# Tile 2's value rows all placed in the gather stage, and tile 3's gates made four slots at a time

## The chip, the cores and the metric

The kernel runs on one core of a Trainium2 chip. The metric is the device time of one execution in microseconds (us); lower is better.

## The reference

Two layers of a diffusion backbone over 512 latent tokens of width 1024 (and 256 context tokens, which only layer 0 needs). Layer 0 mixes tokens by neighbourhood attention, layer 1 by a Fourier transform. After each mixer comes the part that matters here, a PEER layer: each token picks experts and adds up single-neuron experts, in float32.

```python
def block(xt):                                  # 128 tokens
    q = (xt @ w_query).reshape(t, 8, 2, 128)    # 8 heads, two halves
    s = einsum('thpk,pek->thpe', q, sub_keys)   # 128 scores in each half
    s_a, i_a = top_k(s[:, :, 0], 16); s_b, i_b = top_k(s[:, :, 1], 16)
    top_s, pos = top_k(all 256 sums of s_a and s_b, 16)
    idx = the expert of each                    # one of 16384
    g = softmax(top_s)
    act = gelu(einsum('thkd,td->thk', u_tab[idx], xt))
    return einsum('thk,thkd->td', g * act, v_tab[idx])
```

So a token needs 8 x 16 = 128 rows of `u_tab` and, with the weight g * act, 128 rows of `v_tab`, each of 1024 floats.

## The kernel before

The 512 tokens are four tiles of 128, one token to a partition. An *item* is a head of a tile (32 in a layer); a *slot* is one of its 16 chosen experts, so a layer has 512 slots, numbered s = 16 * n + k for item n and slot k. The list `ORDER` fixes the order of the items: items 0 to 23 are tiles 0, 2 and 1 mixed (the *gather stage*), items 24 to 31 are tile 3. `N1` is 24.

**u rows.** In each slot GpSimd (POOL) issues an indirect DMA (line 642, 128 rows of 4 KB, 512 KB in all) into one of a ring of buffers (`U_SLOT`), and VectorE (DVE) multiplies it with the tokens and sums (`dot`, line 1530). Beside that VectorE picks the experts of items two ahead (`PICKS`, the four functions from `halves` to `other_choose`).

**v rows: three ways.** Tiles 0 and 1 don't gather them: their weights are spread into two matrices `w_sp` (128 keys x 128 keys x 128 tokens each), and the whole table `peer_v` is read once by SyncE in 128 blocks of 512 KB and multiplied on TensorE (PE, line 1084). This is the *dense stage*. The matrix of tile 0 is made in the gather stage (the first build), that of tile 1 after the last dot of the gather stage (the *second build*): two groups of four tokens in each of 16 slots from (24, 2) to (25, 1). VectorE makes the left one-hots (`one_hots`, lines 1642 and 1645), ScalarE (ACT) the right ones (`one_hots_1`, lines 1276 and 1279) and copies the product out of PSUM (`keep_1`, line 1283), TensorE multiplies them (`spread_1`, line 1031). The dense blocks start when the last product is made, because they are read into the same buffers as the one-hots.

Tile 2's v rows are gathered by POOL and added on TensorE: ScalarE makes a diagonal matrix of the row's weight (`make_diag`), and `add_row` (line 1011) multiplies it with the row into two PSUM banks. Three buffers take turns. `V_AT` places heads 0 to 5: head h begins five slots into the item after the next, one row in every second slot, in all slots 53 to 307. The 32 rows of heads 6 and 7 stand beside the second build: `LATE_AT` puts two of them into each of its 16 slots, `FETCH_AT` their transfers (three of them in slots 376 to 378, the others in the build), with four buffers of which one is the third buffer of the u ring, so that the first 18 u rows of tile 3 have two.

Tile 3's v rows are gathered by POOL and added by VectorE (`add_row` of the vector engine, line 1662). They run one item behind: in item n the row of slot k - 4 of item n - 1 stands beside the dot of slot k for k from 4 to 15, and the last four rows of that item follow in a bunch. Items 25 to 32 hold them, and 20 of the 128 rows stand behind the last dot. The buffers are three for u and three for v, and four for each from item 28 on. The gates of an item are made at once when its 16 dots are done: one GELU on ScalarE (`gelu`, line 1218), then `weights` on VectorE in slot 3 of the next item.

Each engine and each issuing queue works through its list in order. A wait for a buffer on POOL holds back every transfer behind it, of u rows and v rows alike.

Of the kernel before, what the change touches and what calls it, by code (L numbers as in the profile page):

```python
# [30 lines left out]
PH = 8  # L31
# [13 lines left out]
ORDER = [(0, 0), (0, 1), (2, 0), (0, 2), (2, 1), (0, 3), (0, 4), (2, 2), (0, 5), (0, 6), (2, 3), (0, 7),  # L45
         (1, 0), (2, 4), (1, 1), (1, 2), (2, 5), (1, 3), (1, 4), (2, 6), (1, 5), (2, 7), (1, 6), (1, 7)]
# [26 lines left out]
for _j in range(2 * TOPK):  # L73
    _at = N1 * TOPK + 2 + _j // 2
    LATE_AT.setdefault((_at // TOPK, _at % TOPK), []).append(Z_LATE + _j)
    _at = _at - 1 if _j >= 4 else (N1 * TOPK + 1 if _j == 3 else N1 * TOPK - 8 + _j)
    FETCH_AT.setdefault((_at // TOPK, _at % TOPK), []).append(Z_LATE + _j)
NGRP = P // 4
W0_AT = {}
# [10 lines left out]
def slots():  # L90

    u_slot, u_nth, u_prev, used, last = [], [], [], [0] * 9, [None] * 9
    for s in range(NROW):
        if s < APART:
            c = (0, 1, 2, 3, 7, 8)[s % 6]
        elif s < N1 * TOPK:
            c = (4, 5, 0, 1, 2, 3)[(s - APART) % 6]
        elif s < N1 * TOPK + 18:
            c = s % 2
        elif s < N4 * TOPK:  # L100
            c = (s - N1 * TOPK) % 3
        else:
            c = (0, 1, 2, 6)[s % 4]
# [11 lines left out]
def value_slots():  # L115

    v_slot, v_nth, v_prev, used, last = [], [], [], [0] * 5, [None] * 5
# [14 lines left out]
U2_LAST = max(s for s in range(N1 * TOPK) if U_SLOT[s] == 2)  # L132
U2_AGAIN = min(s for s in range(N1 * TOPK, NROW) if U_SLOT[s] == 2)
V4_FIRST = min(z for z in range(HK) if V_SLOT[z] == 4)
V4_LAST = max(z for z in range(HK) if V_SLOT[z] == 4)
# [47 lines left out]
def build(nc, x, cT, ctx_in, normT, w_mod, bmodT, w_qkv, w_o, bias_in, w_fno, w_query, keysT,  # L183
          peer_u0, peer_u1, peer_v0, peer_v1, norm_fin, dft_ch, dft_pos, ident_in, iota_in, out):
    peer_u, peer_v = [peer_u0, peer_u1], [peer_v0, peer_v1]
    with ExitStack() as ctx:
# [73 lines left out]
        v_row = [modb[:, GM, :], r3[:, 4096:5120], r3[:, 5120:6144], r2[:, 0:1024], r3[:, 2048:3072]]  # L260
# [14 lines left out]
        diag_late = keys[:, 0, :, :]  # L275
# [78 lines left out]
        v_in = [sem(f"v_in{i}") for i in range(5)]  # L354
# [86 lines left out]
        def diag_of(z):  # L441
            return diag[:, z % 4, :] if z < Z_LATE else diag_late[:, z % 2, :]
# [161 lines left out]
        def _(pool):  # L604
# [35 lines left out]
            for L in range(DEPTH):  # L640
# [5 lines left out]
                def u_row_of(n, k):  # L646
# [6 lines left out]
                    if s == U2_AGAIN:  # L653
                        pool.wait_ge(v_pe, HK * L + V4_LAST + 1)
# [6 lines left out]
                def v_row_of(t, z):  # L661
# [3 lines left out]
                    if zz == V4_FIRST:  # L665
                        pool.wait_ge(u_free, NROW * L + U2_LAST + 1)
# [23 lines left out]
        def _(pe):  # L690
# [4 lines left out]
            for L in range(DEPTH):  # L695
# [348 lines left out]
                for n in range(N1 + 3):  # L1044
# [13 lines left out]
                    for k in range(TOPK):  # L1058
# [15 lines left out]
                        for z in LATE_AT.get((n, k), []):  # L1074
                            add_row(z)
# [15 lines left out]
        def _(act):  # L1091
            act.wait_ge(s_small, 16 * NSMALL)
            act.activation(silu[:], craw[:], ACT.Silu).then_inc(s_silu, 1)
            for L in range(DEPTH):
# [228 lines left out]
                for n in range(NITEM + 1):  # L1323
                    for k in range(TOPK):
                        if k == 0 and n and ORDER[n - 1][0] >= 2:
                            gelu(n - 1)
                        if k == 8 and n < NITEM and ORDER[n][0] >= 2:
# [545 lines left out]
```

## Time and profile before

| | |
|---|---|
| median of 3 runs | 3346.67 us (3343.37 to 3350.12) |
| the profiled execution, its own time | 3352.93 us |
| its span | 3351.1 us |
| mean granted TensorE clock | 0.889 of 2.4 GHz |
| busy share PE, DVE, ACT, POOL | 74%, 74%, 25%, 51% |
| moved from memory | 1040 MB, 311 GB/s over the span |

The two layers have the same stages. Of layer 0 the gather stage ends at 1286 us, the second build at 1377 us, the dense blocks at 1838 us and tile 3 at 1885 us; of layer 1 the same four ends are at 2743, 2833, 3281 and 3339 us.

### The profile page before, as it was taken

To read this page: it belongs to the slowest core of one execution; us is meant where nothing else is said; L and a number is where in the kernel's file an instruction comes from. 1 tells how busy PE (TensorE), PEld (TensorE's weight loads), DVE (VectorE), ACT (ScalarE), POOL (GpSimd) and SP (SyncE) were. 2 spreads that over 40 slices of the span, in tenths; PEclk is the share of its full clock that TensorE was granted. 3 is DMA by queue.
4 is the path that set the end of the run, shared out by engine and by line. 5 is a ranking of instruction groups with operands and counts; after the bars stand their busy time and mean duration, and the time that the engine had idled before them with its cause. 6 is when DMAs were issued, how large, how long until landed. Compare 5 with 4: busy or idle time off the path is not lost.

```text
span 3351.1 us, 26993 instructions
## 1 busy us (share of the span) xinstructions
PE 2489.7 (74%) x7540; PEld 1272.8 (38%) x7540; DVE 2472.4 (74%) x5343; ACT 853.4 (25%) x2014; POOL 1716.6 (51%) x1659
## 2 busy tenths in 40 slices
PE   8999998476555536999998397575655249999991
PEld 3546674232222224444443243232222225444440
DVE  2564346978989997766666739889899986766767
ACT  2003342111126675300000212110166655000000
POOL 0001123767777765544555206767777745445454
PEclk9999998798888857999999699798887559999996
DMA  8672005899999997999999537999999978999997
GB/s 316 242 253 86 23 26 202 295 361 369 377 343 376 385 314 259 339 387 379 397 404 408 176 113 273 351 358 390 357 385 376 320 273 292 391 381 397 396 401 292
DMA packets 295942, 1044.13 MB, mean 312 GB/s; under 512 B 30336, under 2 KB 30720, under 8 KB 295424
## 3 DMA queue, kind: packets, MB, share of 16 engines
q0 software_dynamic: 231744, 847.35, 68.0%
q1 hardware_dynamic: 64064, 195.21, 15.2%
q8 instruction: 57, 0.93, 0.1%
q14 instruction: 77, 0.63, 0.1%
HBM read 1040.34 MB, written 2.10 MB: 311 GB/s over the span
## 4 chain that ended last, share of the span: by engine, by line
DMA 27%; DVE 24%; PE 23%; POOL 15%; issue 8%; ACT 1%; SPq 0%; DVEq 0%; ACTq 0%; POOLq 0%
DMA r<-peer_u,idx 13%; POOL r L642 11%; DMA r<-peer_v,idx 10%; DVE r L1530 9%; POOL modb L642 5%; PE ps L1011 4%; DVE modb L1530 3%; PE ps L856 3%; PE ps L788 2%; PE ps L798 2%; DVE ps L1662 2%; DMA modb<-peer_v,idx 2%; PE ps L878 2%; PE ps L806 2%; PE ps L941 2%
## 5 line engine op out<-in xcount | busy, mean ns | idle before, releaser
L642 POOL DMA_INDIRECT r<-peer_u,idx x788 | 858.4, 1089 | 614.6 <-DVE r L1530 235.0
L1530 DVE CUSTOM_DVE_ANT_0 r<-r 128x1024 f32<-128x1024 f32 x524 | 632.8, 1224 | 245.5 <-DMA r<-peer_u,idx 241.9
L642 POOL DMA_INDIRECT r<-peer_v,idx x360 | 377.3, 1048 | 333.3 <-DVE ps L1662 210.9
L1084 PE MATMUL ps<-r 128*128 128x512 f32 x1152 | 507.0, 595 | 9.3 <-DMA r<-peer_v 9.3
L1011 PE MATMUL ps<-r 128*128 128x512 f32 x512 | 284.0, 685 | 199.4 <-DMA r<-peer_v,idx 168.2
L1084 PE MATMUL ps<-modb,r 128*128 128x512 f32 x896 | 395.4, 593 | 3.8 <-DMA modb<-peer_v 3.7
L1530 DVE CUSTOM_DVE_ANT_0 r<-r,ps 128x1024 f32<-128x1024 f32 x264 | 314.2, 1216 | 57.9 <-DMA r<-peer_u,idx 55.1
L1084 PEld LDWEIGHTS ps<-r 128*128 128x128 f32 x1152 | 219.3, 191 | 288.6 <-issue 273.4
L1662 DVE SCALAR_TENSOR_TENSOR ps<-r,ps 128x1024 f32<-128x1024 f32 x182 | 234.4, 1288 | 105.5 <-DMA r<-peer_v,idx 99.0
L642 POOL DMA_INDIRECT modb<-peer_u,idx x236 | 250.2, 1060 | 90.1 <-issue 59.3
L1021 PE MATMUL ps<-r 128*128 128x128 f32 x512 | 104.4, 370 | 229.7 <-ACT r L1258 229.6
L1011 PE MATMUL ps<-modb,r 128*128 128x512 f32 x256 | 138.0, 665 | 166.7 <-DMA modb<-peer_v,idx 150.9
L1084 PEld LDWEIGHTS ps<-modb,r 128*128 128x128 f32 x896 | 169.4, 190 | 221.2 <-issue 207.0
L642 POOL DMA_INDIRECT modb<-peer_v,idx x152 | 163.2, 1074 | 138.8 <-DVE ps L1662 65.7
L878 PE MATMUL ps<-r 128*128 128x512 f32 x512 | 230.4, 604 | 3.8 <-ACT r L1141 2.5
L1011 PEld LDWEIGHTS ps<-r 128*128 128x128 f32 x512 | 97.1, 209 | 349.1 <-issue 296.1
L1218 ACT ACTIVATE r<-r 128x16 f32<-128x16 f32 x16 | 3.4, 215 | 884.4 <-DVE r L1530 884.4
L1530 DVE CUSTOM_DVE_ANT_0 modb<-modb,ps 128x1024 f32<-128x1024 f32 x152 | 181.5, 1218 | 16.2 <-DMA modb<-peer_u,idx 13.9
L1021 PEld LDWEIGHTS ps<-r 128*128 128x128 f32 x512 | 94.4, 271 | 255.5 <-ACT r L1258 240.9
L1253 ACT ACTIVATE r<-iota,r 128x128 f32<-128x128 f32 x512 | 155.6, 387 | 0.0
L878 PEld LDWEIGHTS ps<-r 128*128 128x128 f32 x512 | 98.7, 196 | 123.6 <-issue 123.6
L1011 PEld LDWEIGHTS ps<-modb,r 128*128 128x128 f32 x256 | 47.7, 206 | 243.0 <-issue 202.9
(207 smaller groups left out, 3609.9 us busy)
## 6 DMA issues: line engine op xcount, KB each, us to landing
r<-peer_v SPq DMA_DIRECT2D x144, 512.0 KB, 6.8
modb<-peer_v SPq DMA_DIRECT2D x112, 512.0 KB, 6.8
r<-w_mod POOLq DMA_DIRECT2D x20, 2048.0 KB, 8.7
r<-w_query SPq DMA_DIRECT2D x8, 2048.0 KB, 13.2
r<-peer_u,idx POOLq DMA_INDIRECT x788, 6.6
r<-w_qkv SPq DMA_DIRECT2D x6, 2048.0 KB, 11.5
r<-w_mod SPq DMA_DIRECT2D x4, 2048.0 KB, 16.1
r<-bias_in SPq DMA_DIRECT2D x3, 2048.0 KB, 11.6
```

The costliest lines, as they stand in the source:

```text
L642: pool.indirect_dma_start(out=dst, out_offset=None, in_=table, in_offset=bass.IndirectOffsetOnAxis(ap=idx[:, t, col:col + 1], axis=0)).the ...
L788: ins = pe.matmul(dst[:, 0:width], w[:, k, blk * P:(blk + 1) * P], src[:, k, :], start=(k == 0), stop=(k == KD - 1))
L798: ins = pe.matmul(dst, lhs, w[:, k, :], start=(k == 0), stop=(k == KD - 1))
L806: ins = pe.matmul(dst, w[:, k, blk * P:(blk + 1) * P], hT[:, k, :], start=(k == 0), stop=(k == KD - 1))
L856: ins = pe.matmul(ps[:, OUT_BANK[L][t] + half, :], lhs(k), w_out(half, k), start=(k == 0), stop=(k == KD - 1))
L878: ins = pe.matmul(ps[:, 2, :], hxT[t][:, k, :], wq[:, c4, k, :], start=(k == 0), stop=(k == KD - 1))
L1011: ins = pe.matmul(ps[:, half, :], diag_of(z), v_row[c][:, half * BIG:(half + 1) * BIG], start=(z == 0), stop=(z == HK - 1), skip_group_che ...
L1021: ins = pe.matmul(ps[:, 5 + g % 2, :].rearrange("p (a q) -> p q a", q=4)[:, q, :], ab0[g % 2][:, 1, q, :], ab0[g % 2][:, 0, q, :], start=T ...
L1084: ins = pe.matmul(ps[:, 4 + 2 * i + half, :], w_sp[i][:, a, :], d_row[D_SLOT[a]][:, half * BIG:(half + 1) * BIG], start=(a == 0), stop=(a ...
L1253: ins = act.activation(ab[:, s, q, :], iota128[:], ACT.Abs, scale=-1.0, bias=tr[0][:, s, 4 * g + q:4 * g + q + 1])
L1530: dve.tensor_tensor_reduce(u_row[c], u_row[c], tokens_of(n), 1.0, 0.0, ALU.mult, ALU.add, out).then_inc(u_free, 1)
L1662: dve.scalar_tensor_tensor(acc, v_row[c], gate, acc, ALU.mult, ALU.add).then_inc(v_dve, 1)
```

## The change

`ORDER` is rearranged inside the gather stage, so that tile 2's last head is item 20 and not 21. All 128 of tile 2's rows are placed by `V_AT`: heads 0, 1, 2 and 4 with a row in every third slot, heads 3, 5, 6 and 7 in every second. The slots are 53 to 98, 101 to 146, 149 to 194, 197 to 227, 229 to 274, 277 to 307, 309 to 339 and 341 to 371. `LATE_AT` and `FETCH_AT` are gone, with the fifth v buffer and the waits for it; the u ring has three buffers from item 24 on.

Tile 3's gates are made in groups of four slots: four GELUs of 128 x 4 and four `weights_part` to a head. Its v rows stand at `ADD_AT`, 128 rows spread evenly over slots 404 to 517, six of them behind the last dot (slot 511).

```diff
-ORDER = [(0, 0), (0, 1), (2, 0), (0, 2), (2, 1), (0, 3), (0, 4), (2, 2), (0, 5), (0, 6), (2, 3), (0, 7),
-         (1, 0), (2, 4), (1, 1), (1, 2), (2, 5), (1, 3), (1, 4), (2, 6), (1, 5), (2, 7), (1, 6), (1, 7)]
+ORDER = [(0, 0), (0, 1), (2, 0), (0, 2), (0, 3), (2, 1), (0, 4), (0, 5), (2, 2), (0, 6), (0, 7), (2, 3),
+         (1, 0), (2, 4), (1, 1), (1, 2), (2, 5), (1, 3), (2, 6), (1, 4), (2, 7), (1, 5), (1, 6), (1, 7)]
...
-for _i in range(PH - 2):
+V_STEP = [3, 3, 3, 2, 3, 2, 2, 2]
+for _i in range(PH):
     for _m in range(TOPK):
-        _at = (ITEM[2, _i] + 1) * TOPK + 5 + 2 * _m
+        _at = (ITEM[2, _i] + 1) * TOPK + 5 + V_STEP[_i] * _m
...
-Z_LATE = (PH - 2) * TOPK
-LATE_AT, FETCH_AT = {}, {at: [z] for at, z in V_AT.items()}
...
+GATES = PH + 4 * PH
+ADD_AT = {}
+for _z in range(HK):
+    _at = (N1 + 1) * TOPK + 4 + _z * 114 // HK
+    ADD_AT.setdefault((_at // TOPK, _at % TOPK), []).append(_z)
...
-        elif s < N1 * TOPK + 18:
-            c = s % 2
...
-        if Z_LATE <= z < HK:
-            c = (0, 1, 2, 4)[z % 4]
-        else:
-            c = z % 3 if z < HK + (N4 - 1 - N1) * TOPK else z % 4
+        c = z % 3 if z < HK + (N4 - N1) * TOPK - 8 else z % 4
...
 # POOL
-                        for z in FETCH_AT.get((n, k), []):
-                            v_row_of(2, z)
-                        if n > N1 and k >= 4:
-                            v_row_of(3, (n - N1 - 1) * TOPK + k - 4)
-                    if n > N1:
-                        for k in range(TOPK - 4, TOPK):
-                            v_row_of(3, (n - N1 - 1) * TOPK + k)
+                        if (n, k) in V_AT:
+                            v_row_of(2, V_AT[n, k])
+                        for z in ADD_AT.get((n, k), []):
+                            v_row_of(3, z)
...
 # ScalarE
+                def gelu_part(n, q):
+                    part = gg_pre(n)[:, 4 * q:4 * q + 4]
+                    act.wait_ge(u_free, NROW * L + n * TOPK + 4 * q + 4)
+                    act.activation(part, part, ACT.Gelu).then_inc(gel_ok, 1)
...
+                        if k == 0 and n > N1:
+                            gelu_part(n - 1, 3)
+                        if k == 0 and N1 <= n < NITEM:
+                            gate_exp(n)
+                        if k in (4, 8, 12) and N1 <= n < NITEM:
+                            gelu_part(n, k // 4 - 1)
...
 # VectorE
+                        if k == 2 and n > N1:
+                            weights_part(n - 1, 3)
+                        if k in (6, 10, 14) and N1 <= n < NITEM:
+                            weights_part(n, (k - 6) // 4)
```

## Rows read from the trace of the kernel before

**Rows 1.** Page, part 2: DMA busy tenths in 40 slices of 84 us.

```profile
DMA  8672005899999997999999537999999978999997
```

**Rows 2.** Windows by stage: us; busy us (instructions) of each engine; clock, DMA share, GB/s.

```profile
655.00:1150.00 495.00, 304.43 (x784) 138.03 (x785) 432.92 (x1069) 160.65 (x406) 365.04 (x351) 0.88 0.97 372
1150.00:1284.00 134.00, 31.88 (x126) 26.66 (x124) 129.19 (x332) 84.94 (x217) 84.18 (x78) 0.52 0.88 308
...
2112.00:2608.00 496.00, 313.67 (x795) 142.03 (x795) 435.41 (x1081) 164.00 (x417) 365.37 (x353) 0.87 0.98 374
2608.00:2741.00 133.00, 29.46 (x114) 25.23 (x114) 128.00 (x325) 81.51 (x206) 83.04 (x76) 0.51 0.87 305
2741.00:2833.00 92.00, 87.53 (x377) 54.57 (x377) 63.14 (x178) 57.47 (x143) 48.49 (x45) 0.95 0.79 261
2837.00:3281.00 444.00, 441.28 (x1026) 193.70 (x1024) 302.73 (x515) 20.15 (x33) 222.94 (x208) 1.00 1.01 393
...
3298.00:3340.00 42.00, 0.00 (x0) 0.00 (x0) 34.29 (x29) 2.39 (x6) 16.57 (x18) 0.50 0.70 234
```

**Rows 3.** Windows of 50 us in the gather stage, columns as before (the fifth: POOL).

```profile
2550.00:2600.00 50.00, 33.57 (x93) 15.70 (x92) 44.31 (x111) 35.14 (x95) 38.10 (x40) 0.92 1.03 410
...
2650.00:2700.00 50.00, 10.73 (x41) 9.26 (x42) 49.17 (x127) 32.60 (x83) 34.41 (x30) 0.50 0.88 303
```

**Rows 4.** Windows of line 1530, the dot (two records to one dot).

```profile
2608.00:2741.00 133.00, 88.67 (x152) 0.51 0.87 305
...
2550.00:2600.00 50.00, 30.28 (x53) 0.92 1.03 410
```

**Rows 5.** Windows of line 1011, tile 2's rows on TensorE: PE, then weight loads.

```profile
2608.00:2741.00 133.00, 0.00 (x0) 0.00 (x0) 0.51 0.87 305
2741.00:2833.00 92.00, 56.11 (x120) 21.96 (x120) 0.95 0.79 261
```

**Rows 6.** Waits in the second build of layer 1: us in total, times, longest.

```profile
DVE r L1530 <- DMA r<-peer_u,idx: 27.5, 15, 4.0
POOL r L642 <- PE ps L1011: 18.6, 19, 1.7
```

**Rows 7.** Timeline of the second build of layer 1: start, us, instruction.

```profile
2742.93 1.34 DVE L1645 TENSOR_SCALAR modb<-iota,r 128x128 f32<-128x128 f32 x4
...
2744.32 3.79 PE L1031 MATMUL ps<-modb 128*128 128x128 f32 x16 [2.68 <-DVE modb L1645]
...
2746.75 1.10 DVE L1645 TENSOR_SCALAR r<-iota,r 128x128 f32<-128x128 f32 x4
...
2747.51 1.26 ACT L1276 ACTIVATE r<-iota,r 128x128 f32<-128x128 f32 x4
...
2748.81 0.72 ACT L1279 ACTIVATE r<-r,ones 128x512 f32<-128x512 f32 x1
...
2749.44 0.58 ACT L1283 ACTIVATE r<-ps 128x512 f32<-128x512 f32 x1
...
2797.13 1.95 PE L1031 MATMUL ps<-modb 128*128 128x128 f32 x16
...
2832.83 0.92 SPq L568 DMA_DIRECT2D modb<-peer_v  x2
```

**Rows 8.** Page, part 6: indirect transfers of u rows, us from issue to landing.

```profile
r<-peer_u,idx POOLq DMA_INDIRECT x788, 6.6
```

**Rows 9.** Page, part 5: the GELU of a head; busy us, mean ns.

```profile
L1218 ACT ACTIVATE r<-r 128x16 f32<-128x16 f32 x16 | 3.4, 215 | 884.4 <-DVE r L1530 884.4
```

**Rows 10.** DMA view, 2837 to 3281 us: GB/s in 40 slices of 11 us.

```profile
GB/s 355 400 409 408 375 307 415 408 410 409 405 334 358 327 411 409 410 409 333 389 411 410 409 409 378 366 411 409 409 410 410 376 380 411 412 408 410 396 394 411
```

**Rows 11.** Timeline of the last adds of tile 3, layer 1 (line 1662).

```profile
3295.32 1.29 DVE L1662 SCALAR_TENSOR_TENSOR ps<-r,ps 128x1024 f32<-128x1024 f32 x1
...
3297.86 1.29 DVE L1662 SCALAR_TENSOR_TENSOR ps<-r,ps 128x1024 f32<-128x1024 f32 x1
...
3336.14 1.29 DVE L1662 SCALAR_TENSOR_TENSOR ps<-r,ps 128x1024 f32<-128x1024 f32 x1 [0.84 <-DMA r<-peer_v,idx]
```

More of the change, by code:

```diff
@@ L115, in value_slots @@
 def value_slots():
-    v_slot, v_nth, v_prev, used, last = [], [], [], [0] * 5, [None] * 5
+    v_slot, v_nth, v_prev, used, last = [], [], [], [0] * 4, [None] * 4
     for z in range(2 * HK):
-        if Z_LATE <= z < HK:
-            c = (0, 1, 2, 4)[z % 4]
-        else:
-            c = z % 3 if z < HK + (N4 - 1 - N1) * TOPK else z % 4
+        c = z % 3 if z < HK + (N4 - N1) * TOPK - 8 else z % 4
         v_slot.append(c)
@@ L131 @@
 V_SLOT, V_NTH, V_PREV, V_USES = value_slots()
[L132 to L135, printed above, removed]
 def dense_slots():
@@ L353, in build @@
         u_in = [sem(f"u_in{i}") for i in range(9)]
-        v_in = [sem(f"v_in{i}") for i in range(5)]
+        v_in = [sem(f"v_in{i}") for i in range(4)]
         d_in = [sem(f"d_in{i}") for i in range(5)]
@@ L441, in diag_of @@
         def diag_of(z):
-            return diag[:, z % 4, :] if z < Z_LATE else diag_late[:, z % 2, :]
+            return diag[:, z % 4, :]
         def gg_top(n):
@@ L1324, in _ @@
                     for k in range(TOPK):
-                        if k == 0 and n and ORDER[n - 1][0] >= 2:
+                        if k == 0 and n and ORDER[n - 1][0] == 2:
                             gelu(n - 1)
-                        if k == 8 and n < NITEM and ORDER[n][0] >= 2:
+                        if k == 8 and n < N1 and ORDER[n][0] == 2:
                             gate_exp(n)
+                        if k == 0 and n > N1:
[4 more added lines that the diff above has]
+                            gelu_part(n, k // 4 - 1)
                         if (n, k) == (10, 8):
@@ L1369, in _ @@
                                 keep_1(g)
-                        for z in LATE_AT.get((n, k), []):
-                            make_diag(z)
                     if n == 28:
@@ L1626, in weights @@
                     t, h = ORDER[n]
-                    i = h if t == 2 else PH + h
+                    i = h
                     q = n % 4
-                    dve.wait_ge(gel_ok, 2 * PH * L + i + 1)
+                    dve.wait_ge(gel_ok, GATES * L + i + 1)
                     dve.reciprocal(gate_r[:, q:q + 1], gsum[:, q:q + 1]).then_inc(rec_ok, 1)
@@ L1633, in weights, with weights_part @@
                                              ALU.mult, ALU.mult).then_inc(w_ok, 1)
+                def weights_part(n, part):
+                    h = ORDER[n][1]
+                    q = n % 4
+                    dve.wait_ge(gel_ok, GATES * L + PH + 4 * h + part + 1)
+                    if part == 0:
+                        dve.reciprocal(gate_r[:, q:q + 1], gsum[:, q:q + 1]).then_inc(rec_ok, 1)
+                        dve.wait_ge(rec_ok, 2 * PH * L + PH + h + 1)
+                    pre, top = gg_pre(n)[:, 4 * part:4 * part + 4], gg_top(n)[:, 4 * part:4 * part + 4]
+                    dve.scalar_tensor_tensor(pre, pre, gate_r[:, q:q + 1], top, ALU.mult, ALU.mult).then_inc(w_ok, 1)
                 def one_hots(g):
@@ L1748, in _ @@
                             dot(n, k)
-                        if k == 3 and n and ORDER[n - 1][0] >= 2:
+                        if k == 3 and n and ORDER[n - 1][0] == 2:
                             weights(n - 1)
+                        if k == 2 and n > N1:
+                            weights_part(n - 1, 3)
+                        if k in (6, 10, 14) and N1 <= n < NITEM:
+                            weights_part(n, (k - 6) // 4)
                         each = TOPK // max(len(PICKS.get(n, [])), 1)
@@ L1777, in _ @@
                                 finish(1 + i, i, ps[:, 4 + 2 * i:6 + 2 * i, :].rearrange("p a n -> p (a n)"))
-                        if n > N1 and k >= 4:
-                            if (n, k) == (N1 + 1, 4):
-                                dve.wait_ge(v_pe, HK * L + HK)
-                                finish(0, 2, acc)
-                                dve.wait_ge(y_ok, NT * L + 1)
-                            add_row((n - N1 - 1) * TOPK + k - 4)
-                    if n > N1:
-                        for k in range(TOPK - 4, TOPK):
-                            add_row((n - N1 - 1) * TOPK + k)
+                        if (n, k) == (N1 + 1, 4):
+                            dve.wait_ge(v_pe, HK * L + HK)
+                            finish(0, 2, acc)
+                            dve.wait_ge(y_ok, NT * L + 1)
+                        for z in ADD_AT.get((n, k), []):
+                            add_row(z)
                 dve.wait_ge(v_dve, HK * L + HK)
```

24 lines of the change are left out of this document (5 added, 19 removed).

## The prediction

> **What bounds the kernel now.** I read the page's forty slices first, to see where transfers leave room: the DMA engines are nearly full except in the two mixers, at the seam between gather and dense stage, and at the end of a layer [rows 1]. Then the windows by stage. A layer's expert part has four stretches that follow one another, and each has another limit [rows 2]:
>
> - The gather stage while tile 2's heads 0 to 5 are added (2112 to 2608): DMA share 0.98 at 374 GB/s, VectorE busy 435 of 496 us. Both are near their limit.
> - The gather stage afterwards (2608 to 2741): VectorE is busy 128 of 133 us, DMA runs at 305 GB/s, TensorE's clock is at its lower level nearly throughout (0.51). VectorE is the limit and transfers have room.
> - The second build: TensorE is busy 87.5 of 92 us at 0.95 clock, DMA moves 261 GB/s. TensorE is the limit.
> - The dense stage: TensorE is busy 441 of 444 us and DMA is at 393 GB/s. Dense blocks are paced by TensorE; whatever DMA they leave goes to tile 3's rows, and tile 3 ends last, 56 us behind the dense blocks. What sets the end is therefore the sum of bytes behind the build, and then the adds at the end.
>
> Layer 0 has the same first two stretches to within a microsecond [rows 2], so I cost one layer and double it.
>
> **The build: what goes.** From the first one-hot of VectorE to the first dense block's issue it takes 2832.83 - 2742.93 = 89.9 us, or 5.62 us for each of 16 slots [rows 7]. Of TensorE's 87.5 us, 56.1 are tile 2's late rows [rows 5]; the change takes them all away. What remains is the next slowest of three chains:
>
> - VectorE's own work for a slot is seen where nothing holds it: from the one-hots at 2742.93 to the next slot's at 2746.75, with the dot between, 3.82 us. That makes 61 us for 16 slots.
> - ScalarE makes its one-hots in 2.02 us (2747.51 to the end of the operation at 2748.81), waits for a product, and copies it out in 0.58 us. The product is half of 3.79 us at the lower clock, half of 1.95 us at the upper one [rows 7]. So the loop is 4.5 us or 3.6 us: 72 us for the build, or under VectorE's 61.
> - u rows: VectorE now waits 27.5 us for them in the build, and POOL waits 18.6 us for buffers that tile 2's rows hold in TensorE [rows 6], u rows queued behind. With no late v rows and three u buffers a row is issued about 10 us ahead and lands in 6.6 us [rows 8]: hidden.
>
> Which clock TensorE has is open, as its work falls to 31 us of some 65. I take 4.2 us a slot, between the two loops, 67 us. The GELUs of four slots cost ScalarE some 0.2 us each (that of sixteen takes 215 ns [rows 9]), but each must wait for the dot of the slot before, and three of them stand in the build: 2 us with the waits. So 69 us, a gain of 21. Ends: VectorE's floor alone gives 29, 4.8 us a slot (the loop at the lower clock with 0.3 us of hand-over) gives 13. The diagonals leave ScalarE's list here; they reappear in the gather stage, where ScalarE is busy 81.5 of 133 us [rows 2].
>
> **The gather stage: what comes.** 29 rows more (three of the 32 were fetched there already). Where a row stands in every second slot and nothing else disturbs, 50 us hold 26.5 dots and 40 transfers: 1.89 us a slot, 1.25 us a row [rows 3, 4]. Without v rows 76 dots take 133 us, 1.75 us a slot [rows 4]. So heads 6 and 7 in slots 309 to 371 turn 62 slots of 1.75 into slots of 1.89 us: +9 us. Before slot 309 the same 96 rows stand as now, but mostly with a third instead of half a row to a slot. Now full and empty stretches take turns, which leaves the mean at 496 / 353 = 1.41 us a row [rows 2] against 1.25 at best; an even flow should win some of that back, and I take 4 of the 55 us between. Sum: +5. Ends: if evening wins 24, -15. If it wins nothing and the 94 rows of slots 309 to 371 go at 1.41 us each, they take 132 instead of 109 us: +24. TensorE's own new work here is some 55 us in 133, of which 29 are used [rows 2]. POOL has 94 issues of 1.09 us (83.04 / 76) [rows 2] in some 120 us: not the limit. VectorE's own work, dots and picks, stays as it is.
>
> The Trainium skill speaks against this part. The page "DMA: Bandwidth & Descriptors", section "Where 436 GB/s comes from", holds that transfers from memory bind at about 358 GB/s for a core. By that figure the stage's 225 MB and 15 MB more would take 671 us instead of 629, +42 a layer. The trace has 410 GB/s over 50 us here, and 393 over the whole dense stage [rows 2, 3], so I don't put the cap there; a stage that can't be driven over its present mean is a rival below.
>
> **Tile 3: what moves.** At equal bytes behind the build, the length from the build's end to the layer's end stays, except for two things. First, the tail. From 3297.86 to 3337.43 are 39.6 us for 20 adds and the finishing of two tiles (four operations of the adds' size, 5.2 us at 1.29), so 1.72 us an add. Beside dots a pair takes 3297.86 - 3295.32 = 2.54 us, 1.27 each [rows 11]. Fourteen adds move there: 14 x 0.45 = 6 us. Second, the dense stage. Between dips the flow is 408 to 412 GB/s, but once in an item, where four slots have no v row and the queue has just waited on a bunch of four, it falls to 307 to 380, which makes the mean 393 [rows 2, 10]. An even flow at 410 would fit 444 x 17 / 410 = 18 us of transfers more, 14 rows, that no longer stand at the end. I take 8 us of it. Together 14; ends 5 (the tail alone, dips kept) and 24 (both whole). The 24 more GELUs and gate products to a layer are 0.2 us each, and lie beside transfers; in the tail two or three of them show. Exp and GELU still change twice a head, so table loads stay. The dense blocks' end is TensorE's and moves with the build; tile 3 ends 56 us behind it, so it doesn't become the bound.
>
> **Sum.** A layer: -21 + 5 - 14 = -30 us, two layers -60. The profiled execution took 3352.93 us, 6 above the median of the runs: 3293 for it, 3287 as a median.
>
> **Rivals.**
>
> - A, the build stays long: TensorE at the lower clock, ScalarE's loop with hand-overs sets 4.8 us a slot. For it: 0.51 clock where TensorE does little [rows 2]. Against it: at that clock it would be busy 3.8 of 4.8 us, more than in the gather stage, where the clock is 0.87. -13 + 5 - 14, twice: -44, 3303 us.
> - B, the dense stage's dips stay (in-order waits of POOL on VectorE, not the placing, make them): -21 + 5 - 5, twice: -42, 3305 us.
> - C, the gather stage is full at its present mean: 29 rows at 1.41 us are +41. -21 + 41 - 14 = +6, twice +12, 3359 us. It decides from +35 a layer. For it: DMA share is 0.97 and 0.98 at 372 and 374 GB/s; against: 1.25 us a row where both flows run.
> - D, slower by TensorE: a row costs TensorE 1.85 us at the upper clock (3.7 at the lower, by doubling), a group of the first build half of 1.95 or of 3.79. At the lower clock two slots of heads 6 and 7 need 3.7 + 0.4 x 1.9 = 4.5 us against 3.8; with ScalarE's one-hots between say 5.1, and POOL's u rows wait behind the v buffers: 62 x (2.55 - 1.75) = +50. -21 + 50 - 14 = +15, twice: +30, 3377 us. It decides from 2.3 us a slot. Against it: in slots with the same load now (2550 to 2600) the clock is 0.92.
>
> **Chances.** The forecast 0.50 (3268 to 3308 as its own range), A 0.15, B 0.12, C 0.10, D 0.05, better than the forecast (evening wins much in both stages, about 3250) 0.08. A change under 0.2%, 6.7 us, can't be told from none. C lies near that line, so part of it counts as same. Faster 0.85, same 0.04, slower 0.11. The range reaches over A and B and part of the way to C, and down to both evenings won: 3250 to 3335.
>
> **What would show it.** Build from first one-hot to first dense issue: 65 to 72 us, with VectorE busiest (over 3.8 us a slot means ScalarE's loop or TensorE's clock). Gather stage from 655 to its last dot: 634 us, its last third at 390 to 410 GB/s and a clock near 0.9; over 660 us is C, with waits of POOL on line 1011 D. Dense stage: the once-in-an-item dips gone, mean over 400 GB/s. From last dot to last add: some 15 us instead of 40. The prediction is wrong above all if the gather stage grows by more than 24 us a layer.

## The result, and the profile after

The changed kernel takes 3292.44 us (median of four runs, 3280.75 to 3294.47) where the kernel before, on the same chip, takes 3348.39 (four runs, 3343.37 to 3351.55). The ratio is 0.9819, with a 95% interval from 0.9802 to 0.9835: 61 us faster by the ratio, 56 by the medians. Two further comparisons, below, gave 0.9848 and 0.9822. The forecast was 3287, its range 3250 to 3335.

The profiled execution took 3280.75 us, 12 less than the median of its kernel, and that of before stands 5 above its own. So the two traces differ by 72 us, more than the kernels do. Below, a stage of the changed kernel is a mean over both layers of three profiles, unless a single trace is named.

The windows by stage of the changed kernel; columns and stretches as in [rows 2]:

```profile
655.00:1150.00 495.00, 332.27 (x802) 146.46 (x803) 438.33 (x1094) 165.70 (x423) 376.11 (x357) 0.88 0.99 378
1150.00:1291.00 141.00, 73.61 (x236) 35.76 (x234) 124.42 (x307) 89.83 (x234) 97.94 (x100) 0.93 0.96 378
2080.00:2580.00 500.00, 337.73 (x820) 151.92 (x821) 446.43 (x1117) 174.96 (x446) 378.68 (x366) 0.88 1.00 384
2580.00:2711.00 131.00, 70.47 (x218) 34.09 (x216) 115.10 (x287) 80.40 (x210) 89.53 (x91) 0.90 0.96 371
2714.00:2781.00 67.00, 39.99 (x256) 37.06 (x256) 64.41 (x193) 47.88 (x115) 16.87 (x18) 0.86 0.44 134
2785.00:3226.00 441.00, 440.14 (x1016) 192.90 (x1016) 311.28 (x525) 23.77 (x50) 230.10 (x212) 0.99 1.02 404
3251.00:3266.00 15.00, 0.00 (x0) 0.00 (x0) 13.90 (x13) 2.30 (x4) 3.01 (x4) 0.50 0.45 154
```

Four things are to be seen against [rows 2]. The last third of the gather stage is full: POOL issues 91 transfers in 131 us where it issued 76 in 133, DMA goes from 305 to 371 GB/s, the granted clock from 0.51 to 0.90. The second build is 67 us long instead of 92, VectorE is busy for 64 of them, and DMA idles (0.44). The dense stage moves 404 GB/s instead of 393. And what stands behind the last dot is 15 us.

By stage, in us a layer. The build row runs to the first dense issue, as in [rows 7]; the dense row runs from there to the end of its products; the last row is the remaining stretch to the end of the last add. Before is one profile, both layers; "changed" is the mean of six layers with their spread.

| | before | changed | forecast | measured |
|---|---|---|---|---|
| gather stage, first dot to first one-hot of the build | 732.2, 732.1 | 741.4 (736.3 to 749.0) | +5 | +9 |
| second build | 89.5, 89.9 | 67.0 (66.3 to 67.7) | -21 | -23 |
| dense blocks | 459.1, 448.7 | 455.8 | 0 | +2 |
| dense end to last add | 48.4, 55.9 | 32.1 (26.0 to 35.5) | -14 | -20 |
| sum | | | -30 | -32 |

Unrounded the sum is -31.5, twice that is -63; the three comparisons say -51 to -61 by the ratios. The profiles are single executions.

**The build.** Its timeline in the changed kernel, layer 1 (start, us, instruction, and in brackets what it waited for):

```profile
2714.03 1.34 DVE L1642 TENSOR_SCALAR modb<-iota,r 128x128 f32<-128x128 f32 x4
...
2717.84 1.33 DVE L1642 TENSOR_SCALAR r<-iota,r 128x128 f32<-128x128 f32 x4
...
2721.31 0.60 ACT L1266 ACTIVATE r<-ps 128x512 f32<-128x512 f32 x1 [0.78 <-PE ps L1013]
2721.65 0.08 DVE L1517 DVE_READ_ACCUMULATOR2_ANT r<- 128x1 f32 x1
2721.65 1.12 DVE L1642 TENSOR_SCALAR modb<-iota,r 128x128 f32<-128x128 f32 x4
...
2725.18 0.60 ACT L1266 ACTIVATE r<-ps 128x512 f32<-128x512 f32 x1 [0.78 <-PE ps L1013]
...
2772.16 1.33 DVE L1642 TENSOR_SCALAR modb<-iota,r 128x128 f32<-128x128 f32 x4
...
2780.34 0.82 SPq L557 DMA_DIRECT2D modb<-peer_v  x2
```

VectorE begins slot after slot 3.81 us apart (2717.84, 2721.65), the 3.82 that [rows 7] showed between two slots that nothing held. ScalarE's copy comes 3.8 to 3.9 us apart, with a wait of 0.78 us for the product: its loop fits under VectorE's. The first fifteen slots take 58.1 us, 3.88 each (2714.03 to 2772.16); the sixteenth, with the last products and copies up to the first dense issue, takes 8.2 us. The wait for u rows, 27.5 us in [rows 6], is 1.0 us:

```profile
POOL r L631 <- DVE r L1517: 50.9, 17, 5.4
...
ACT r L1266 <- PE ps L1013: 19.6, 17, 4.8
...
DVE r L1517 <- DMA r<-peer_u,idx: 1.0, 1, 1.0
```

It has turned round: now POOL waits 50.9 us for VectorE to free a buffer.

**The dense stage and the end.** DMA view, 2785 to 3226 us, GB/s in 40 slices of 11 us (before: [rows 10]):

```profile
GB/s 389 412 410 409 409 410 409 409 409 409 407 408 409 408 409 409 385 342 383 410 317 414 408 410 409 410 409 409 409 409 409 410 408 410 410 409 409 409 409 409
```

Of the six dips between the first and the last slice two are left, in the middle. Then the last adds, behind the last dot (3249.17 to 3250.39), in the timeline:

```profile
3249.17 1.22 DVE L1517 CUSTOM_DVE_ANT_0 r<-r 128x1024 f32<-128x1024 f32 x1
...
3250.36 4.07 DVE L1659 SCALAR_TENSOR_TENSOR ps<-r,ps 128x1024 f32<-128x1024 f32 x3
...
3255.14 1.29 DVE L1659 SCALAR_TENSOR_TENSOR ps<-modb,r,ps 128x1024 f32<-128x1024 f32 x1 [0.58 <-DMA modb<-peer_v,idx]
...
3261.13 4.07 DVE L1659 SCALAR_TENSOR_TENSOR ps<-r,ps 128x1024 f32<-128x1024 f32 x3
```

The last add ends at 3265.20, 14.8 us behind the last dot's end, where [rows 11] has 39.6 between the same two marks.

### The profile page after: what moved, and what is told of

Its sections match the earlier page's. It is cut to its first block, busy times and chain, and to the rows that moved or that the text cites. A ratio compares the mean times of both kernels' runs of the same rounds, so it can differ in the third digit from the quotient of the medians.

```text
span 3278.9 us, 27093 instructions
## 1 busy us (share of the span) xinstructions
PE 2528.7 (77%) x7540; PEld 1273.4 (39%) x7540; DVE 2473.4 (75%) x5391; ACT 857.6 (26%) x2058; POOL 1704.0 (52%) x1659
## 4 chain that ended last, share of the span: by engine, by line
DMA 32%; DVE 24%; PE 19%; POOL 16%; issue 7%; ACT 2%; SPq 0%; DVEq 0%; ACTq 0%; POOLq 0%
DMA r<-peer_u,idx 13%; POOL r L631 11%; DMA r<-peer_v,idx 9%; DVE r L1517 8%; DMA modb<-peer_v,idx 5%; POOL modb L631 5%; DMA modb<-peer_u,idx 4%; DVE ps L1659 3%; PE ps L770 3%; PE ps L780 3%; PE ps L838 2%; DVE modb L1517 2%; PE ps L788 2%; PE ps L923 2%; PE ps L860 1%
## 5 line engine op out<-in xcount | busy, mean ns | idle before, releaser
L631 POOL DMA_INDIRECT r<-peer_u,idx x788 | 840.1, 1066 | 625.0 <-DVE r L1517 283.2
L1517 DVE CUSTOM_DVE_ANT_0 r<-r 128x1024 f32<-128x1024 f32 x508 | 613.8, 1223 | 179.1 <-DMA r<-peer_u,idx 176.6
L993 PE MATMUL ps<-r 128*128 128x512 f32 x680 | 393.7, 710 | 270.6 <-DMA r<-peer_v,idx 231.9
L1064 PE MATMUL ps<-r 128*128 128x512 f32 x1152 | 505.7, 594 | 9.4 <-DMA r<-peer_v 9.4
L1064 PE MATMUL ps<-modb,r 128*128 128x512 f32 x896 | 401.5, 601 | 9.8 <-DMA modb<-peer_v 9.8
L993 PE MATMUL ps<-modb,r 128*128 128x512 f32 x344 | 198.9, 707 | 206.1 <-DMA modb<-peer_v,idx 180.6
L1517 DVE CUSTOM_DVE_ANT_0 r<-r,ps 128x1024 f32<-128x1024 f32 x280 | 331.7, 1217 | 29.7 <-DMA r<-peer_u,idx 27.0
L1064 PEld LDWEIGHTS ps<-r 128*128 128x128 f32 x1152 | 218.8, 190 | 287.5 <-issue 271.1
L993 PEld LDWEIGHTS ps<-r 128*128 128x128 f32 x680 | 132.3, 214 | 473.0 <-issue 400.0
L1064 PEld LDWEIGHTS ps<-modb,r 128*128 128x128 f32 x896 | 171.0, 192 | 230.8 <-issue 217.5
L860 PE MATMUL ps<-r 128*128 128x512 f32 x512 | 234.9, 613 | 3.8 <-ACT r L1121 2.5
L993 PEld LDWEIGHTS ps<-modb,r 128*128 128x128 f32 x344 | 65.9, 212 | 306.2 <-issue 253.8
L1517 DVE CUSTOM_DVE_ANT_0 modb<-modb,ps 128x1024 f32<-128x1024 f32 x136 | 162.7, 1217 | 26.8 <-DMA modb<-peer_u,idx 25.7
L860 PEld LDWEIGHTS ps<-r 128*128 128x128 f32 x512 | 101.9, 201 | 132.6 <-issue 132.6
L1517 DVE CUSTOM_DVE_ANT_0 modb<-modb,r 128x1024 f32<-128x1024 f32 x100 | 120.8, 1224 | 33.6 <-DMA modb<-peer_u,idx 32.1
L602 POOL DMA_DIRECT2D r<-w_mod x20 | 17.9, 896 | 227.6 <-DVE modb L1417 183.7
```

The source lines that it names most:

```text
L631: pool.indirect_dma_start(out=dst, out_offset=None, in_=table, in_offset=bass.IndirectOffsetOnAxis(ap=idx[:, t, col:col + 1], axis=0)).the ...
L860: ins = pe.matmul(ps[:, 2, :], hxT[t][:, k, :], wq[:, c4, k, :], start=(k == 0), stop=(k == KD - 1))
L993: ins = pe.matmul(ps[:, half, :], diag_of(z), v_row[c][:, half * BIG:(half + 1) * BIG], start=(z == 0), stop=(z == HK - 1), skip_group_che ...
L1064: ins = pe.matmul(ps[:, 4 + 2 * i + half, :], w_sp[i][:, a, :], d_row[D_SLOT[a]][:, half * BIG:(half + 1) * BIG], start=(a == 0), stop=(a ...
L1517: dve.tensor_tensor_reduce(u_row[c], u_row[c], tokens_of(n), 1.0, 0.0, ALU.mult, ALU.add, out).then_inc(u_free, 1)
```

## The experiments

Ratios are to the kernel before, run beside each. The first four kernels ran together, then the next four, then the last four; within such a set the chip is the same. By stage (mean of the two layers of a kernel's profile, us): gather, build, and dense end to last add.

| | median us (runs) | ratio, 95% | gather | build | end |
|---|---|---|---|---|---|
| changed, again | 3300.54 (5) | 0.9848 (0.9827 to 0.9869) | 743.7 | 67.0 | 30.7 |
| tile 3's part alone | 3329.34 (6) | 0.9929 (0.9911 to 0.9948) | 734.2 | 90.9 | 37.2 |
| tile 2's part alone | 3333.64 (6) | 0.9933 (0.9913 to 0.9954) | 741.6 | 70.6 | 47.6 |
| heads 6, 7 left out | 3258.03 (6) | 0.9730 (0.9701 to 0.9759) | 724.3 | 66.1 | 32.4 |
| all heads every second slot | 3317.06 (4) | 0.9877 (0.9858 to 0.9896) | 757.0 | 67.5 | 31.6 |
| two u buffers | 3308.36 (4) | 0.9857 (0.9835 to 0.9879) | 745.0 | 66.9 | 33.8 |
| whole gates, even rows | 3311.06 (4) | 0.9869 (0.9849 to 0.9890) | 746.3 | 66.5 | 37.3 |
| three rows fetched early | 3297.14 (5) | 0.9833 (0.9809 to 0.9857) | 744.9 | 65.3 | 32.3 |
| one pace, 2.5 slots | 3306.02 (5) | 0.9865 (0.9843 to 0.9887) | 750.4 | 65.6 | 32.7 |
| spreading alone | 3340.99 (12) | 0.9967 (0.9952 to 0.9982) | 728.2 | 91.1 | 53.7 |
| changed, third time | 3299.90 (5) | 0.9822 (0.9797 to 0.9846) | 743.0 | 67.7 | 32.0 |
| half of heads 6, 7 added | 3294.71 (5) | 0.9826 (0.9803 to 0.9849) | 741.9 | 67.0 | 33.9 |

**The changed kernel again**, unaltered. 

> The changed kernel once more, on the chip of the runs beside it: 3292 us by its four runs so far. Its profile should again have a second build of 66 us, a gather stage some 5 us longer than before and 15 to 20 us less between the end of the dense blocks and the last add, in each layer.

3300.54 us, 0.9848. The same kernel's gather stage took 736.3 to 749.0 us in six layers: a difference of 10 us in one layer of one profile says nothing.

**Tile 3's part alone**: the kernel before with `ADD_AT` and the gates in groups of four.

```diff
-                        if n > N1 and k >= 4:
-                            v_row_of(3, (n - N1 - 1) * TOPK + k - 4)
+                        for z in ADD_AT.get((n, k), []):
+                            v_row_of(3, z)
...
+                        if k in (4, 8, 12) and N1 <= n < NITEM:
+                            gelu_part(n, k // 4 - 1)
```

> The kernel before with tile 3's part alone (gates in groups of four, v rows spread evenly). My account gives this part 14 us a layer by the prediction and 17 to 20 by the profile of the changed kernel: 3310 to 3320 us, with the once-in-an-item dips of the dense stage gone and the second build still at 90 us. The rival, that the dips come from in-order waits whatever the placing and the gain is only the shorter tail, gives 5 us a layer: 3337 us.

24 us by the ratio, 12 a layer (9 to 15): the 14 of the prediction lies inside, the 17 to 20 that I read from the profile don't, nor does the rival's 5. The build stays (90.9 us), the end falls from 52.1 to 37.2 us a layer, and the mean of the dense stage rises from 393 to 404 GB/s. The gather stage has the list of the kernel before, and took 729.2 and 739.2 us.

**Tile 2's part alone**: the changed kernel with tile 3's rows and gates as before.

```diff
-    _at = (N1 + 1) * TOPK + 4 + _z * 114 // HK
-    ADD_AT.setdefault((_at // TOPK, _at % TOPK), []).append(_z)
+    _n, _k = N1 + 1 + _z // TOPK, _z % TOPK
+    ADD_AT.setdefault((_n, min(_k + 4, TOPK - 1)), []).append(_z)
...
-                        if k in (4, 8, 12) and N1 <= n < NITEM:
-                            gelu_part(n, k // 4 - 1)
```

> Tile 2's part alone (all its v rows in the gather stage, new order of items, three u buffers from item 24 on); tile 3 as in the kernel before. My account: 23 us a layer from the build, less 5 in the gather stage: 3311 us, with the tail from dense end to last add still at 48 to 56 us. The rival, that part of the build's gain is given back because the dense stage starts earlier with the same backlog, gives less than half of it: above 3330 us.

22 us by the ratio, where my account had 36. By stage a layer gains 19 us in the build (23 in the changed kernel) and 4 at the end, but the gather stage is 9 us longer instead of 5, and the dense blocks take 4.5 us more than before. The time is the rival's, above 3330 us, but its reason shows at most in the longer dense blocks, as the end didn't grow. The two parts add up within the intervals: 0.71% and 0.67% against 1.52% for both on this chip.

Here the build is 70.6 us and not 67.0, and its timeline in layer 1 shows the loop of rival A at work:

```profile
2760.55 2.02 PE L1013 MATMUL ps<-modb 128*128 128x128 f32 x16 [1.75 <-ACT modb L1262]
...
2761.71 0.60 ACT L1266 ACTIVATE r<-ps 128x512 f32<-128x512 f32 x1 [0.78 <-PE ps L1013]
...
2765.49 0.60 ACT L1266 ACTIVATE r<-ps 128x512 f32<-128x512 f32 x1 [0.78 <-PE ps L1013]
...
2769.88 1.28 ACT L1193 ACT_TABLE_LOAD   x1
...
2771.18 0.31 ACT L1193 ACTIVATE r<-r,gneg 128x16 f32<-128x16 f32 x1
...
2773.60 3.75 PE L1013 MATMUL ps<-modb 128*128 128x128 f32 x16 [3.47 <-ACT modb L1262]
...
2775.68 0.60 ACT L1266 ACTIVATE r<-ps 128x512 f32<-128x512 f32 x1 [1.70 <-PE ps L1013]
...
2780.38 0.60 ACT L1266 ACTIVATE r<-ps 128x512 f32<-128x512 f32 x1 [1.70 <-PE ps L1013]
...
2780.38 0.69 DVE L1633 TENSOR_TENSOR r<-iota,r 128x512 f32<-128x512 f32 x1 [0.58 <-PE ps L1013]
```

At the upper clock two groups' products take 2.02 us, ScalarE waits 0.78 for one, and its copies follow at 3.78 us. Later the products take 3.75, the wait is 1.70, the copies stand 4.70 us apart, and VectorE waits too (0.58). That holds for three slots; in the others of the first fifteen VectorE keeps its 3.81 us. The fall of the clock came right behind a stretch in which ScalarE did a table load and an exp and TensorE waited 3.47 us for it.

The kernel with whole gates and even rows has the same list in its build, and there too the clock falls behind this table load and slots take 4.70 us. Its builds are still shorter, 66.9 and 66.2 us at a mean granted clock of 0.86 and 0.89, against 71.5 and 69.7 at 0.74 and 0.79. Most of the difference, 2.6 us, lies between the start of the last slot and the first dense issue: 9.7 us here, where the clock fell a second time, and 7.1 there, where it didn't. Why it fell in one profile and not in the other stays open.

**Heads 6 and 7 of tile 2 left out**: the changed kernel without these 32 rows; they are missing from the output.

```diff
-for _i in range(PH):
+for _i in range(PH - 2):
...
-                                        start=(z == 0), stop=(z == HK - 1), skip_group_check=True)
+                                        start=(z == 0), stop=(z == HV - 1), skip_group_check=True)
```

> The changed kernel without the value rows of heads 6 and 7 of tile 2 (they are neither fetched nor added, so tile 2 lacks their part). It prices these 32 rows in the gather stage. My account, 1.89 us instead of 1.75 us a slot over 62 slots, gives 9 us a layer: 3274 us. The rival, that the gather stage is full of transfers at its mean rate (1.41 us a row), gives up to 41 us a layer: 3210 us.

The gather stage is 724.3 us, 17 less than the changed kernel's 741.4 (40 us in the whole by the ratios 0.9848 and 0.9730). That is twice what I expected, and well under the rival's 41. VectorE's list has two waits here that the changed kernel lacks; neither shows in the trace, where VectorE waits for u rows alone in the gather stage. Two windows late in the stage, of layer 0, first of the changed kernel and then of this one:

```profile
1155.40:1205.40 50.00, 29.00 (x91) 14.02 (x92) 44.73 (x113) 32.25 (x84) 39.02 (x37) 1.00 1.00 395
1205.40:1255.40 50.00, 30.15 (x92) 14.15 (x91) 43.68 (x109) 35.47 (x95) 37.80 (x41) 0.97 1.03 409
```

```profile
1155.50:1205.50 50.00, 12.46 (x48) 10.69 (x48) 48.83 (x129) 34.75 (x90) 33.99 (x30) 0.50 0.89 308
1205.50:1255.50 50.00, 14.85 (x58) 12.79 (x58) 49.09 (x125) 33.70 (x88) 27.32 (x29) 0.50 0.89 303
```

Without the rows VectorE is busy 98 of 100 us; with them 88, and DMA is full. The same 100 us in the windows of the dot's line, changed kernel and then this one (two records to a dot):

```profile
1155.40:1205.40 50.00, 30.80 (x52) 1.00 1.00 395
1205.40:1255.40 50.00, 30.95 (x51) 0.97 1.03 409
```

```profile
1155.50:1205.50 50.00, 33.14 (x59) 0.50 0.89 308
1205.50:1255.50 50.00, 33.61 (x58) 0.50 0.89 303
```

51.5 dots against 58.5: 1.94 us a slot against 1.71, and 62 slots x 0.23 = 14 us. What the slots wait for stands in the waits of the same 100 us (us in total, times, longest), first of the changed kernel:

```profile
PE ps L993 <- DMA r<-peer_v,idx: 25.6, 15, 2.6
PE ps L993 <- DMA modb<-peer_v,idx: 13.4, 7, 3.2
DVE modb L1517 <- DMA modb<-peer_u,idx: 6.5, 5, 2.2
DVE r L1517 <- DMA r<-peer_u,idx: 5.2, 7, 1.5
...
POOL r L631 <- PE ps L993: 0.3, 1, 0.3
```

```profile
DVE r L1521 <- DMA r<-peer_u,idx: 0.3, 1, 0.3
```

VectorE waits 11.7 us for u rows with the 32 rows and 0.3 us without them: 11.7 us in 51.5 slots are the 0.23. TensorE itself waits 39 us for v rows to land, and POOL waits 0.3 us for TensorE. Over the whole gather stage VectorE waits for u rows 60 us a layer in the kernel before (62.0 and 57.9), 70 in the changed kernel (63 to 76 in six layers) and 56 without the rows (58.7 and 53.8), while its busy time is 654 to 661 us in all three. The stage's 9 us more are these waits.

**Half of heads 6 and 7 added**: the right half of these 32 rows is left out of the output; it is fetched, and waited for, but not multiplied.

```diff
-                    for half in range(2):
+                    for half in range(2 if z < 96 else 1):
```

> The changed kernel, but of heads 6 and 7 of tile 2 only the left half (512 of 1024 columns) is added on TensorE: the right half of these 32 rows is left out of the output. Transfers, waits and diagonals are the same; TensorE has 32 products of 128 x 512 less, some 30 us of its 60 for these rows. Theory 1 (the 14 to 22 us that these rows cost a layer are transfers: 16 MB more in a stage whose DMA engines are near their limit): gather stage as in the changed kernel, 737 to 747 us, ratio equal to it. Theory 2 (they are TensorE's time or what its clock does to it, rival D): the stage falls by half the price or more, 7 to 15 us a layer, and the ratio by 0.004 to 0.009.

Ratio 0.9826 against 0.9822 for the changed kernel on the same chip, gather stage 741.9 against 743.0. Its windows of the dot's line:

```profile
1155.10:1205.10 50.00, 29.62 (x49) 0.60 0.99 382
1205.10:1255.10 50.00, 30.94 (x52) 0.64 1.02 409
```

The granted clock is 0.60 and 0.64 where the changed kernel has 1.00 and 0.97, and 50.5 dots are made instead of 51.5: the lower clock, with half of these products to make, costs one dot at most. All engines in the same windows:

```profile
1155.10:1205.10 50.00, 31.34 (x66) 15.13 (x64) 41.82 (x98) 33.12 (x86) 39.04 (x36) 0.60 0.99 382
1205.10:1255.10 50.00, 29.92 (x66) 14.94 (x66) 44.30 (x117) 33.99 (x92) 37.77 (x41) 0.64 1.02 409
```

TensorE is busy 61 us of the 100, and 59 in the changed kernel: there are fewer products, but at the lower clock each takes longer. So this kernel doesn't take TensorE's time away, as I had meant it to, and can't by itself clear it. The waits above do that for these 100 us: VectorE waits for u rows, and TensorE for v rows, both of them transfers, and hardly anything waits for TensorE.

**All heads in every second slot**: tile 2's rows as in the prediction's dense half throughout, with an empty stretch behind each early head.

```diff
-V_STEP = [3, 3, 3, 2, 3, 2, 2, 2]
+V_STEP = [2] * PH
```

> The changed kernel with every head of tile 2 at a row in every second slot (heads 0, 1, 2 and 4 were at every third). It prices the even flow in the gather stage. My account gave it 4 us a layer of a possible 24: 3300 us. If evenness is worth nothing: 3292; if it wins nearly all of what lies between the mean and the best rate: 3325 us or more.

757.0 us against 741.4: with the same rows, order and transfers, the mixed placing is worth 16 us a layer by the profiles, and VectorE waits 82 us a layer for u rows instead of 70. By the ratios (0.9877 against 0.9830, the mean of the changed kernel's three) it is 16 us in the whole, 8 a layer. Either is more than the 4 I had put.

**Spreading alone**: the kernel before with the changed order and heads 0 to 5 in steps of 3, 3, 3, 2, 3 and 2 slots; heads 6 and 7 beside the build as before.

```diff
-        _at = (ITEM[2, _i] + 1) * TOPK + 5 + 2 * _m
+        _at = (ITEM[2, _i] + 1) * TOPK + 5 + [3, 3, 3, 2, 3, 2][_i] * _m
...
+                        if (n, k) == (20, 0):
+                            dve.wait_ge(v_pe, HK * L + 96)
```

> The kernel before with one thing of the change: the changed order of items and heads 0 to 5 of tile 2 spread over slots 53 to 307 in steps of 3, 3, 3, 2, 3 and 2 slots (before: 2 throughout, so that empty stretches stand between the heads). Heads 6 and 7 stay beside the second build, and tile 3 is as before. It prices the evenness by itself, which I had put at 4 us a layer. If a row of heads 6 and 7 cost 14 to 20 us a layer in the gather stage, as leaving them out of the changed kernel says, and the stage grew by only 4 to 14 us, the spreading must have won 8 to 17 us a layer: gather stage 716 to 724 us against 732, kernel 3322 to 3340 us against 3355, ratio 0.990 to 0.995. The rival, evenness worth the 4 us of the prediction: 728 us, ratio 0.998. Build and tail as in the kernel before (89.5 and 50 us) by both.

0.9967 (0.9952 to 0.9982), 11 us, or 3 to 8 a layer. The 8 to 17 that I expected by now are not there; the rival, the prediction's 4 us, lies inside. The profile can't say more: its gather stage is 728.2 us against 732.1 (7.5 less in one layer, 0.5 in the other), but in tile 3's part alone the old list took 729.2 and 739.2 us, and VectorE waits 60 us a layer for u rows with the spreading as without it. The profiled execution was also the slowest of the twelve, 12 us above their median. So spreading is worth some 4 us a layer where the last third of the stage has no v rows, and more once all 128 rows have to fit. The added wait in the diff costs nothing that the trace shows. The new order of the items and the new steps were not taken apart.

**One pace of 2.5 slots** for all 128 rows, with tile 2's heads as items 2, 4, 7, 9, 12, 14, 17 and 19.

```diff
-        _at = (ITEM[2, _i] + 1) * TOPK + 5 + V_STEP[_i] * _m
+        _at = 3 * TOPK + 5 + (5 * (TOPK * _i + _m)) // 2
```

> The changed kernel with all 128 of tile 2's value rows at one even pace, a row every 2.5 slots from slot 53 to 370, instead of every third slot for four heads and every second for the other four; tile 2's heads become items 2, 4, 7, 9, 12, 14, 17 and 19, so that each head's gates are ready in time. Theory 1 (evenness is what the gather stage pays for: a row in every second slot throughout made it 12 to 19 us longer than the mixed three-and-two placing): the gather stage of a layer, first dot to first one-hot of the second build, falls from 737 to 746 us to some 733 to 737, and the kernel is 10 to 20 us faster than the changed one, some 0.980 of the kernel before. Theory 2 (what counts is the stretch in which no row stands, and the changed kernel has hardly any left): no difference, ratio 0.984 as the changed kernel.

Worse than both expectations: 0.9865, and 750.4 us of gather stage. Evenness for its own sake isn't what pays, as far as this kernel tells: it has another order of items too, and takes tile 1's tokens from PSUM from item 15 on instead of 14. The dot's windows of layer 0 in three stretches (100 to 250, 350 to 450 and 600 to 700 us behind the first dot), the changed kernel and then this one:

```profile
655.40:805.40 150.00, 98.27 (x168) 0.89 1.00 383
905.40:1005.40 100.00, 57.46 (x95) 0.89 0.98 365
1155.40:1255.40 100.00, 61.74 (x103) 0.98 1.02 402
```

```profile
656.90:806.90 150.00, 90.88 (x153) 0.88 0.98 375
906.90:1006.90 100.00, 59.23 (x99) 0.91 0.97 356
1156.90:1256.90 100.00, 63.26 (x108) 0.83 1.01 392
```

In the first stretch the changed kernel, at a row in three slots, makes 84 dots to 76.5 and moves more bytes besides. In the other two, mostly at a row in two slots, it makes 2 and 2.5 fewer. Why a row in 2.5 slots goes so much worse than one in 3 early in the stage (375 GB/s, and VectorE waits 7.9 us for u rows from 756.9 to 806.9 us) wasn't found.

**Two u buffers** in tile 3's first 18 slots, as before the change.

```diff
+        elif s < N1 * TOPK + 18:
+            c = s % 2
```

> The changed kernel with only two u buffers in the first 18 slots of tile 3, as before. It tells whether the build is short because tile 2's rows left TensorE and POOL's queue, or because the u ring got its third buffer. With two buffers a row is issued when the dot two slots before is done, 6.5 us ahead at 3.8 us a slot, and lands in some 5 to 6.6 us: nearly hidden, build 66 to 72 us, 3292 to 3302 us. The rival, that the third buffer carries the gain: a build of 80 us or more, 3320 us.

Build 66.9 us, ratio 0.9857 beside 0.9848, and VectorE waits 0.6 us for u rows in the build: the third buffer isn't a part of the gain that can be measured. What the build's u rows waited for before was no short ring but the rows of tile 2 ahead of them in POOL's list, 18.6 us [rows 6].

**Whole gates, even rows**: tile 3's rows one to a slot, each head's gates made at once as before, 14 more rows behind the last dot.

```diff
-    _at = (N1 + 1) * TOPK + 4 + _z * 114 // HK
+    _at = min((N1 + 1) * TOPK + 4 + _z, NITEM * TOPK + 15)
```

> The changed kernel with the gates of tile 3 made once for a head as before, and its v rows even, one to a slot from slot 404 on, so that 20 of them stand behind the last dot. It takes the tail's part back and keeps the even flow: my account has 6 us a layer for the tail and 8 to 14 for the flow, so 3304 us, with no dips in the dense stage. The rival, that the earlier gates are what brings the gain: 3330 us.

The dips go without the groups of four: 405 GB/s in the mean. The end is 37.3 us, between 47.6 (tile 2's part alone) and 32.1 (changed). So of tile 3's gain some 10 us are the even flow and 5 the groups, which let the rows stand earlier.

**Three of tile 3's rows fetched in the build**, where DMA is at 134 GB/s.

```diff
+                        if (n, k) in EARLY:
+                            v_row_of(3, EARLY[n, k])
```

> The changed kernel with the first three v rows of tile 3 fetched in the second build, into buffers that lie idle there, and added where they were. DMA is at 135 GB/s in the build and full behind it, so three transfers of 1.28 us should leave the full stretch: 4 us a layer, 3284 us. If the end is not set by the bytes behind the build: no change, 3292 us.

0.9833, end 32.3 us: not to be told from the changed kernel, the 4 us a layer don't show.

## Why the prediction held, and which of its terms were off

The sign, the size and the places were as forecast: 56 to 61 us in the first comparison against 60. Part of the agreement is luck: a layer's gather stage cost 4 us more than forecast and tile 3 gained 6 more, which nearly cancel, and the build's term came out right from wrong parts. The changed kernel beats each part alone, and none of the variants that compute the whole beats it; the early fetch and the two u buffers can't be told from it.

**Build, -21 forecast, -23 measured.** The step "the next slowest of three chains" held: VectorE at 3.81 us sets it in nearly all slots, and where the clock is long enough at its lower level ScalarE's loop does, at 4.70. I had the loop at 3.6 and 4.5; the runs have 3.78 and 4.70, so at the upper clock both chains are nearly equal. My 4.2 us a slot, taken as a mean of the two loops, is not what happened. In the changed kernel's six layers the first fifteen slots took 3.86 to 3.88 us each, 58 in all, and none took more than 4.5; the rest of the 67.0 us is the last slot with its hand-over to the dense blocks, 8.2 or 9.8 us, which I had counted as one slot like the others. 16 x 4.2 = 67 was luck. The 2 us on top, for the GELUs, I can't find: the slots that hold gate products take 0.1 to 0.7 us more. Rival A, all slots at 4.8, never came: 71.5 us with a clock of 0.74 is the most that was seen. The u rows were hidden as said (1.0 us of waits).

**Gather stage, +5 forecast, +9 measured.** The direction and half the size. The term that failed is the price of the late rows' slots. I read 26.5 dots in one window of 50 us, 1.89 us a slot, against 1.75 [rows 3, 4]; the 100 us shown above give 1.94 against 1.71. So 62 slots cost 14 us, not 9, and leaving the rows out gave 17. It is a difference of two nearly equal durations, each from one window, and some 0.05 us on either end made the 5 us. The rate behind it: 78 issues of POOL (37 and 41) in those 100 us of the changed kernel are 1.28 us a transfer, where I had 1.25 from the best window. At 1.5 transfers a slot that is 1.92 us. The forecast of 390 to 410 GB/s for the last third holds for these 100 us alone; with the slots behind the last v row the third had 371 and 378 GB/s.

The other term, "an even flow should win some of that back", was 4 us, and is 3 to 8 where it can be had alone. With all rows in the stage the spreading is worth 8 to 16, as the kernel with a row in every second slot shows; that I hadn't seen, since I priced spreading and new rows one by one. A likely reason, not tested by itself: slots with no v row run at VectorE's 1.71 us and leave transfers unused (306 GB/s in the two windows above), which a full stretch elsewhere then lacks.

Rival C, 1.41 us for each row and +41 a layer, fell: the 32 rows cost 14 to 17 us, and the DMA engines went to 402 GB/s over those 100 us. The page's cap in the Trainium skill ("DMA: Bandwidth & Descriptors", section "Where 436 GB/s comes from"), some 358 GB/s for transfers from memory, isn't seen: the dense stage ran 441 us at a mean of 404. The Trainium skill's page "Perfetto Trace Analysis", section "Roofline", has a core alone bounded by its 16 DMA engines at about 435 GB/s instead; the 409 to 410 of the steady slices lie below that, and agree with it rather than with the cap. Rival D's condition never came: the clock was 0.98 over these 100 us, and POOL waited 0.3 us for TensorE. In the half-adds kernel a clock of 0.62 cost at most one dot in 100 us, with half of the products left out.

**Tile 3, -14 forecast, -20 measured.** The dips went, as the rival B said they might not. The mean rose from 393 to 404 GB/s: 441 x 11 / 0.52 MB are 9 rows, 12 us at 1.28, where I took 8 of at most 18. Behind the last dot stand 15 us instead of 39, but the last dot itself ends later behind the dense blocks (17 us instead of 13): rows that stood behind it before now stand among the dots. The tail's term was 6 us, from 20 adds of 1.72 us; the trace has 21 adds behind the last dot, 1.64 us each, so it should have been 14 x 0.37 = 5, and 5 is what the groups of four bring (37.3 against 32.1 us). Tile 3's part alone gives 15 a layer, which is my 14; tile 2's part alone shows 4 at the same end. I hadn't put anything there, and 26.0 to 35.5 us in the same kernel leave open whether it is real.

## What to carry to other kernels

Rows that cost the bounding engine of a stage (TensorE, in the build) are cheap in a stage where another engine sets the pace and transfers have room, but not free: 56 us of TensorE in the build, which made it 23 us longer, became 14 to 17 us of transfers in the gather stage. Price such a move by the rate of transfers in both stages over a long window, since the difference of two close durations magnifies each error. Where a pipeline ends in a hand-over, price its last slot by itself. And look where an in-order issue queue waits in bunches: placing the same transfers one to a slot, with the gates made as before, took the dense stage from 391 to 405 GB/s (tile 2's part alone, and whole gates with even rows).

## What the runs showed of the chip

- One core held 408 to 410 GB/s from memory for nearly 200 us at a stretch, in 512 KB indirect and direct transfers together.
- With the same instructions the granted clock over a build differs from one execution or layer to the next. The changed kernel's six builds took 66.3 to 66.4 us at 0.86 (three of them) and 67.6 to 67.7 us at 0.80 (three). The builds of two kernels with one list between them took 71.5 and 69.7 us at 0.74 and 0.79, and 66.9 and 66.2 at 0.86 and 0.89. Where two chains bound a stage nearly equally, the slower clock shows in the time.
- A change of ScalarE's table took 1.28 us, with the exp right behind it (from 2769.88 to the exp's start at 2771.18, in the timeline of tile 2's part alone).
